# The keys' shift put into the PSUM bank by ScalarE instead of by a product

## The diff under test

From the third tile on, ScalarE copies the row of key shifts, spread over all 128 rows in the new tile `k_shift_all`, into the tile's key bank (`begin_keys`), and TensorE's products add to what stands there; the product of `two_rows` and `k_shift` is made for the first two tiles only. TensorE waits for the new semaphore `keys_begun` in place of `kd_ready`, for which ScalarE now waits. The first tile's correction of `k_shift` on VectorE waits for both of ScalarE's copies. `sum_squares` writes the squares over the rows that it reads, and the tile `squares` is gone. The load of `x_own` counts on `rows_loaded` and has no semaphore of its own.

```diff
--- before.py
+++ after.py
@@ -194,7 +194,6 @@
     assert xn_place[5][1] == xn_place[0][1] + 5 * 4 * D
     xs = buf("xs", [P, D], START, TAIL)
     xr = buf("xr_s", [P, D], START, TAIL)
-    squares = buf("squares", [P, D], START, TAIL, BF16)
     diag = buf("diag", [P, P], START, TAIL)
     nearer = diag
     gk_bias = buf("gk_bias", [P, DK], START, TAIL)
@@ -220,6 +219,7 @@
     kw_hi, kw_lo = [a for a, _ in kw_place[0::2]], [a for a, _ in kw_place[1::2]]
     two_rows = buf("two_rows", [P, P], START, TAIL, F32R)
     k_shift = buf("k_shift", [P, DK], START, TAIL, F32R)
+    k_shift_all = buf("k_shift_all", [P, DK], START, TAIL)
     m_part = [buf(f"m_part{s}", [P, DK], START, TAIL) for s in range(2)]
 
 
@@ -324,8 +324,8 @@
     sums_ready = sem("sums_ready")
     ada_step, ada_summed, ada_columns, ada_rowed, row_copied, shift_turned, scale_step = (sem(n) for n in (
         "ada_step", "ada_summed", "ada_columns", "ada_rowed", "row_copied", "shift_turned", "scale_step"))
-    lr_shift_done, lr_shift_ready, k_shift_done, k_shift_hi, k_shift_ready = (sem(n) for n in (
-        "lr_shift_done", "lr_shift_ready", "k_shift_done", "k_shift_hi", "k_shift_ready"))
+    lr_shift_done, lr_shift_ready, k_shift_done, k_shift_hi, k_shift_ready, keys_begun = (sem(n) for n in (
+        "lr_shift_done", "lr_shift_ready", "k_shift_done", "k_shift_hi", "k_shift_ready", "keys_begun"))
     xs_loaded, xr_loaded = sem("xs_loaded"), sem("xr_loaded")
     xt_loaded = [sem(f"xt_loaded{s}") for s in range(2)]
     ssq_ready, rms_logged, rms_rough, rms_step, rstd_ready, diag_ready, rb_ready = (sem(n) for n in (
@@ -367,8 +367,8 @@
     rows_loaded, gate_ready = sem("rows_loaded"), sem("gate_ready")
     merged_ready, merged_hi_ready, merged_split = (sem(n) for n in (
         "merged_ready", "merged_hi_ready", "merged_split"))
-    x_own_loaded, fin_ss_ready, fin_sum, fin_logged, fin_rough, fin_step, fin_rstd, fin_gated, fin_ready, out_stored = (sem(n) for n in (
-        "x_own_loaded", "fin_ss_ready", "fin_sum", "fin_logged", "fin_rough", "fin_step", "fin_rstd", "fin_gated", "fin_ready", "out_stored"))
+    fin_ss_ready, fin_sum, fin_logged, fin_rough, fin_step, fin_rstd, fin_gated, fin_ready, out_stored = (sem(n) for n in (
+        "fin_ss_ready", "fin_sum", "fin_logged", "fin_rough", "fin_step", "fin_rstd", "fin_gated", "fin_ready", "out_stored"))
 
     ENGINES = 3
     PE_LAST = {TAIL: (m_done, PRODUCTS), KEYS: (item_done, ITEM_AT["z1", 1] + 1), QUERIES: (item_done, ITEM_AT["q", 1] + 1),
@@ -558,7 +558,7 @@
                 load_chunk(n)
                 if CHUNKS[n] == ("wpg", 0):
                     begin_stage(sp, Y_GLA)
-                    sp.dma_start(x_own[:, :, :], xr_d[FAR:FAR + UN].rearrange("u p n -> p u n")).then_inc(x_own_loaded, 16)
+                    sp.dma_start(x_own[:, :, :], xr_d[FAR:FAR + UN].rearrange("u p n -> p u n")).then_inc(rows_loaded, 16)
             sp.wait_ge(fin_ready, 2)
             sp.dma_start(out_d[0], fin[:, 0, :]).then_inc(out_stored, 16)
             for half in range(2):
@@ -633,14 +633,19 @@
                 for k in tiles:
                     if t == 0:
                         pe.wait_ge(wk_ready, k + 1)
-                    pe.matmul(bank, h_hi[t % 2][:, k, :], wk_hi[:, k, :], start=(k == 0), stop=False)
-                    pe.matmul(bank, h_hi[t % 2][:, k, :], wk_lo[:, k, :], start=False, stop=False)
-                    pe.matmul(bank, h_lo[t % 2][:, k, :], wk_hi[:, k, :], start=False, stop=False)
+                    on = t >= 2
+                    pe.matmul(bank, h_hi[t % 2][:, k, :], wk_hi[:, k, :], start=(k == 0 and not on), stop=False, skip_group_check=on)
+                    pe.matmul(bank, h_hi[t % 2][:, k, :], wk_lo[:, k, :], start=False, stop=False, skip_group_check=on)
+                    last = pe.matmul(bank, h_lo[t % 2][:, k, :], wk_hi[:, k, :], start=False, stop=(on and k == KT - 1), skip_group_check=on)
+                    if on and k == KT - 1:
+                        last.then_inc(k_done, 1)
 
             def keys(t, tiles=range(KT)):
                 if t >= 2:
-                    pe.wait_ge(kd_ready, t - 1)
+                    pe.wait_ge(keys_begun, t - 1)
                 keys_of(t, tiles)
+                if t >= 2:
+                    return
                 bank = ps[:, K_BANK[t % 2]]
                 if t == 0:
                     pe.wait_ge(k_shift_ready, 1)
@@ -775,7 +780,7 @@
             keys(1)
             low_rank(2)
             spread_rstd(3)
-            pe.wait_ge(kd_ready, 1)
+            pe.wait_ge(keys_begun, 1)
             keys_of(2, range(4))
             suffix(1)
             gate_logits(2)
@@ -965,7 +970,7 @@
                 act.wait_ge(xs_loaded, 16 * t + 16)
                 if t >= 1:
                     act.wait_ge(ssq_ready, t)
-                act.activation(squares[0:w, :], xs[0:w, :], ACT.Square, accum_out=ssq[0:w, t:t + 1]).then_inc(ssq_ready, 1)
+                act.activation(xs[0:w, :], xs[0:w, :], ACT.Square, accum_out=ssq[0:w, t:t + 1]).then_inc(ssq_ready, 1)
                 if t % 2 or t == HALO_TILE:
                     act.wait_ge(ssq_ready, t + 1)
                     pair = slice(t - t % 2, t + 1)
@@ -1022,6 +1027,13 @@
                 elif t == 0:
                     act.wait_ge(k_shift_done, 3)
                 act.activation(kw_hi[t % KW][:, :], dec[t % 2][:, :], ACT.Copy).then_inc(kw_hi_ready, 1)
+
+            def begin_keys(t):
+
+                act.wait_ge(kd_ready, t - 1)
+                if t == 2:
+                    act.wait_ge(k_shift_hi, 2)
+                act.activation(ps[:, K_BANK[t % 2]], k_shift_all[:, :], ACT.Copy).then_inc(keys_begun, 1)
 
             def split_wk(tiles):
                 for k in tiles:
@@ -1119,12 +1131,14 @@
             split_xn(0)
             act.wait_ge(k_shift_done, 3)
             act.activation(k_shift[:, :], ps[:, M_BANK[1]], ACT.Copy).then_inc(k_shift_hi, 1)
+            act.activation(k_shift_all[:, :], ps[:, M_BANK[1]], ACT.Copy).then_inc(k_shift_hi, 1)
             split_h(2)
             log_abs(1)
             log_exp(1)
             decay(0)
             log_ln(1)
             split_kw(0)
+            begin_keys(2)
             log_hi(1)
             split_gk(1)
             split_xn(1)
@@ -1135,6 +1149,7 @@
             log_abs(2)
             log_exp(2)
             split_kw(1)
+            begin_keys(3)
             log_ln(2)
             sum_squares(5)
             log_hi(2)
@@ -1156,6 +1171,7 @@
                     if it >= 2:
                         split_kw(it - 1)
                     log_ln(it)
+                    begin_keys(it + 1)
                     sum_squares(it + 4)
                     log_hi(it)
                     for n in before[1:]:
@@ -1573,7 +1590,7 @@
             diagonal(2)
             split_rows(0)
             norm_xt(2)
-            dve.wait_ge(k_shift_hi, 1)
+            dve.wait_ge(k_shift_hi, 2)
             dve.tensor_tensor(k_shift[low, :], ps[low, M_BANK[1]], k_shift[low, :].bitcast(F32), ALU.subtract).then_inc(k_shift_ready, 1)
             add_bias(1)
             split_h(2)
@@ -1908,7 +1925,7 @@
                                   ALU.subtract).then_inc(merged_split, 1)
             split_chunk(CHUNK_AT["wo", 1])
 
-            dve.wait_ge(rows_loaded, 32)
+            dve.wait_ge(rows_loaded, 48)
             for j in range(2):
                 n = ITEM_AT["gate", j]
                 cols = slice(512 * j, 512 * j + 512)
@@ -1932,7 +1949,7 @@
             dve.wait_ge(fin_sum, 1)
             dve.tensor_scalar(fin_part[:, :], fin_part[:, :], 1.0 / D, EPS, ALU.mult, ALU.add).then_inc(fin_sum, 1)
             dve.wait_ge(fin_sum, 2)
-            dve.wait_ge(x_own_loaded, 16)
+            dve.wait_ge(rows_loaded, 48)
 
             def mean_and_gated(tl):
```

## The program it belongs to

```python
ada = jax.nn.silu(c) @ w_ada[l] + b_ada[l]
shift, scale, gate = jnp.split(ada[:, None, :], 3, axis=-1)
h = rms_norm(x, g_pre[l]) * (1.0 + scale) + shift
proj = h @ w_in[l]
(p_in, p_gate, q, k, v, gla_gate, lr_f, lr_b, bg_pool, bg_gla) = jnp.split(proj, split_idx, axis=-1)
...
la_f = jax.nn.log_sigmoid(lr_f @ gk_up_fwd[l] + gk_bias_fwd[l]) / GLA_GATE_NORMALIZER
...
k_end = k * jnp.exp(cum[:, :, -1:] - cum)
chunk_kv = jnp.einsum('bnjhd,bnjhv->nbhdv', k_end, v)      # the states, carried over all chunks
...
merged = jax.nn.sigmoid(bg_pool) * y_pool + jax.nn.sigmoid(bg_gla) * y_gla
x = x + gate * rms_norm(merged @ w_out[l], g_post[l])
```

## Where the time went without the edit

| | before |
|---|---|
| time, median of 3 runs | 576.04 us (574.54 to 582.5) |
| profiled execution, slowest core (its own time is given as this span) | 574.8 us |
| spans of the eight cores in it | 567.5 to 574.8 us |
| PE busy | 524.3 us, 91%, 3364 instructions |
| DVE busy | 416.2 us, 72%, 604 |
| ACT busy | 327.2 us, 57%, 509 |
| POOL busy | 183.9 us, 32%, 143 |
| 160 to 210 us of the span: PE, DVE, ACT busy | 49.15, 43.28, 35.70 us of 50.00, PE clock 1.00 |
| 210 to 260 us | 46.28, 39.40, 39.84 us of 50.00, PE clock 0.97 |

### One profiled run, no edit

One profiled execution on the slowest core, in us unless ns is written; L12 is line 12 of the kernel. 1 busy time (PEld: TensorE's weight loads), 2 busy tenths in 40 slices (PEclk: granted clock), 3 DMA queues, 4 the chain that ended last, 5 costly groups with the idle time before them and its releaser, 6 DMA issues.

```text
span 574.8 us, 10486 instructions; the slowest of 8 cores (567.5 to 574.8 us)
## 1 busy us (share of the span) xinstructions
PE 524.3 (91%) x3364; PEld 461.9 (80%) x3364; DVE 416.2 (72%) x604; ACT 327.2 (57%) x509; POOL 183.9 (32%) x143
## 2 busy tenths in 40 slices
PE   2699896999999999967889898999999999999995
PEld 0256584878787878756689898999999999999995
DVE  0556774979898989769798989667545568667865
ACT  2225673868685868492685825356666736434352
POOL 1015011546463636355790725495000000000000
PEclk9797997999999999999999999999999999999998
DMA  7997417333333332372224341553334667797501
GB/s 223 338 330 221 135 39 217 129 128 130 129 129 128 129 128 98 111 243 74 73 78 144 113 145 62 174 206 139 99 129 147 221 186 255 229 322 272 194 11 74
DMA packets 19830, 91.03 MB, mean 158 GB/s; under 512 B 3248, under 2 KB 3248, under 8 KB 12992
## 3 DMA queue, kind: packets, MB, share of 16 engines
q1 hardware_dynamic: 18912, 85.12, 43.9%
q0 software_dynamic: 576, 4.19, 2.1%
q10 hardware_dynamic: 288, 1.05, 0.6%
HBM read 89.30 MB, written 1.05 MB: 157 GB/s over the span
## 4 chain that ended last, share of the span: by engine, by line
PE 69%; DVE 10%; ACT 7%; issue 6%; DMA 4%; POOL 1%; DVEq 1%; ACTq 1%; POOLq 0%; SPq 0%
PE ps L709 11%; PE ps L711 11%; PE ps L710 11%; PE ps L636 4%; PE ps L637 4%; PE ps L638 4%; PE ps L687 4%; PE ps L689 3%; PE ps L688 3%; PE ps L586 2%; DMA xs<-xr 2%; PE ps L628 2%; DVE w_lo L1486 2%; DMA xt<-xt 2%; DVE m_lo L1650 1%
## 5 line engine op out<-in xcount | busy, mean ns | idle before, releaser
L1486 DVE TENSOR_TENSOR w_lo<-stage,w_hi 128x1024 fp32r<-128x1024 f32 x82 | 111.3, 1373 | 47.2 <-ACT w_hi L1045 47.2
L1045 ACT ACTIVATE w_hi<-stage 128x1024 fp32r<-128x1024 f32 x82 | 85.4, 1056 | 93.6 <-PE ps L711 90.9
L709 PE MATMUL ps<-h_own_hi,w_hi 128*128 128x256 f32 (+1 forms) x384 | 110.0, 286 | 4.0 <-DVE w_lo L1486 4.0
L710 PE MATMUL ps<-h_own_lo,w_hi 128*128 128x256 f32 (+1 forms) x384 | 108.6, 283 | 0.0
L711 PE MATMUL ps<-h_own_hi,w_lo 128*128 128x256 f32 (+1 forms) x384 | 108.4, 282 | 0.0
L2015 POOL TENSOR_TENSOR m_sum<-m_sum,m_part 128x512 f32<-128x512 f32 x56 | 74.2, 1338 | 99.0 <-ACT m_part L1057 98.9
L709 PEld LDWEIGHTS ps<-h_own_hi,w_hi 128*128 128x128 f32 x384 | 72.5, 189 | 5.1 <-issue 4.9
L711 PEld LDWEIGHTS ps<-h_own_hi,w_lo 128*128 128x128 f32 x384 | 72.6, 189 | 0.0
L710 PEld LDWEIGHTS ps<-h_own_lo,w_hi 128*128 128x128 f32 x384 | 72.2, 188 | 0.3 <-issue 0.2
L687 PE MATMUL ps<-kw_hi,xn_hi 128*128 128x512 f32 x112 | 46.1, 412 | 10.3 <-ACT m_part L1057 8.0
L1057 ACT ACTIVATE m_part<-ps,scale_bwd 128x512 f32<-128x512 f32 x56 | 38.1, 682 | 25.2 <-DVE m_sum L1501 21.8
(11 more groups left out here) (265 smaller groups left out, 1371.6 us busy)
## 6 DMA issues: line engine op xcount, KB each, us to landing
stage<-chunks SPq DMA_DIRECT2D x41, 1024.0 KB, 5.8
xs<-xr SPq DMA_DIRECT2D x17, 512.0 KB, 4.4
ada_w<-ada SPq DMA_DIRECT2D x8, 1024.0 KB, 14.6
xt<-xt SPq DMA_DIRECT2D x16, 512.0 KB, 5.7
xr_s<-xr SPq DMA_DIRECT2D x13, 512.0 KB, 3.4
gate_w<-ada POOLq DMA_DIRECT2D x4, 1024.0 KB, 6.4
gk_in<-gk SPq DMA_DIRECT2D x9, 256.0 KB, 5.8
wk_in<-wk SPq DMA_DIRECT2D x4, 512.0 KB, 24.0
```

Of the source, the lines that this page charges most:

```text
L709: pe.matmul(bank, lhs[0], rhs[0], start=first, stop=False)
L710: pe.matmul(bank, lhs[0], rhs[1], start=False, stop=False)
L1045: act.activation(w_hi[w_slot(n)][:, :, cols], stage[n % STAGES][:, :, cols], ACT.Copy).then_inc(chunk_hi, 1)
L1486: dve.tensor_tensor(w_lo[w_slot(n)][:, :, cols], stage[n % STAGES][:, :, cols], w_hi[w_slot(n)][:, :, cols].bitcast(F32), ALU.subtract).th ...
```

## Timing with the edit

The kernel needs nearly the same time, 0.46% more.

The changed kernel took 578.52 us (median of 22 runs), the kernel before in the same comparison 575.82 us (22 runs): ratio 1.0046, 95% interval 1.0029 to 1.0062. By the ratio it is slower by about 2.65 us, well inside 2% and clear of the noise. The forecast was 575.5 us with a range up to 578.0 us. Some executions show a lower granted clock on the cores of one die and take longer; the ratios leave them out (7 of 13 runs of the kernel with the odd write late), and the first series of the kernel with the product put back, where 5 of 7 runs were such, is set aside (ratio 1.0122) for a second one.

The account below looks back on a forecast made before the run. TensorE was taken to set the pace: 576.0 - 2.8 (products left out) + 3.2 (odd-round waits) = 576.4 us if all paid, 573.2 us if none. Most was expected paid: 575.5 us, range 572.5 to 578.0 us.

Parts of the forecast that it names:

- TensorE sets the pace: Stage of the change: TensorE hardly pauses, so leaving out the key shift product in twelve tiles saves 2.8 us.
- the even rounds hide the write: Even rounds on ScalarE: the 0.57 us write is hidden, as ScalarE waits 2.04 us for VectorE's la before la_hi.
- a new wait for ScalarE's share in the odd rounds: TensorE's product needing the bank ScalarE's share reads: waits about 0.65 us in each of five odd rounds, 3.2 us.
- the 0.25 us estimated: Odd rounds: estimated hand-over from the end of ScalarE's share, about 190.8 us, to TensorE going on at 191.05 us.
- 576.4 us if paid in full: Whole kernel: forecast time if every odd round pays its new wait in full; 573.2 us if none does.
- The side case of the forecast: Strongest slow case: later shares also push VectorE, each pair of tiles loses another 0.5 us; 579 us, still within 2%.
- the start, the squares written over the rows and the merged semaphore change nothing: Extra shift copy at the start (0.6 us) falls into gaps; squares and last load's semaphore change no order that matters.

Follow-up runs that it names:

- the kernel with the odd write late: Changed kernel with ScalarE's write of the odd rounds moved behind the second share of its products; ratio to before 0.9981 (0.9952 to 1.0011).
- the kernel with the product put back: Changed kernel with TensorE's key shift product put back beside ScalarE's writes; second series 581.06 us against 576.79 us before, ratio 1.0061.

## Review

### Why the prediction was wrong

**The main cause.** The change costs time because ScalarE's write of the key shift in the odd rounds stands ahead of la_hi (ScalarE's half of the split log decays) and of ScalarE's next share of the state products, in a loop that sets the pace of the far tiles: suffix product on TensorE, ScalarE's odd round up to la_hi and the share, the lists of VectorE and GpSimd up to kw_lo (VectorE's half of the split decayed keys), four of the eight state products on TensorE and back to the next suffix product. On one core, the stretch from the suffix product to VectorE's step behind la_hi grew from 7.53 to 8.05 us, and the other stretches stayed (12.13, 1.05 and 7.38 us before; 12.13, 1.04 and 7.32 us after). Two tiles took 28.04 us before and 28.57 us with the write (medians over eight cores). Five pairs lose 0.53 us each, 2.65 us, the whole of the measured ratio of 1.0046 (1.0029 to 1.0062). With only this write moved behind la_hi and two shares, two tiles took 28.04 us and the ratio was 0.9981 (0.9952 to 1.0011).

**That TensorE sets the pace, so that the product is worth 12 x 0.23 = 2.8 us: wrong, and this is the step that failed.** With the product left out of the kernel before and nothing in its place, two tiles took 28.04 us as before and the ratio was 0.9989 (0.9971 to 1.0008). Its 0.23 us were rightly read as the spacing of starts, but TensorE handed them back as a longer wait for kw_lo in the even round: 0.2 us before, put down to issue, and 0.65 us without the product. The products of the keys run beside the part of the loop that ScalarE, GpSimd and VectorE hold. Busy shares hid this. These are the busy times of 160 to 210 us before, core 3, in the order span, PE, PEld, DVE, ACT, POOL, PE clock, DMA share, GB/s:

```profile
160.00:210.00 50.00, 49.15 (x230) 40.16 (x229) 43.28 (x67) 35.70 (x61) 29.75 (x24) 1.00 0.42 143
```

PE reads 98%, and its records overlap (starts 0.23 us apart, 0.39 us long). The Trainium skill, Perfetto Trace Analysis, section Identifying the Most-Contended Engine, says that matmul busy time is not a good measure of how close a kernel is to its limit, and that the share of the weight loads is to be used, among others, while occupancy serves for VectorE. Here that share is 80% (PEld, 40.16 of 50 us), beside VectorE's 87% (43.28 of 50 us). The two are not on one scale: in the same rows a weight load takes 0.19 us of the 0.227 us between the starts of two products, so a TensorE without a pause would show some 83% (an estimate from these rows), and 80% leaves it little slack. No engine's share named the limit.

**That the even rounds hide the write: right.** There la_hi waited 2.04 us for VectorE before and 1.55 us after, and with only the odd rounds' write moved nothing of the loss was left.

**That TensorE gets a new wait for ScalarE's share in the odd rounds: right in kind, somewhat smaller, but not the thing that costs.** The forecast had 0.65 us for each; the trace has 0.48 us (0.62 us between two starts that were 0.14 us apart). The write held ScalarE for 0.52 us, not 0.57 us, and the hand-over from the share's end to the product took 0.14 us, not the 0.25 us estimated. The forecast then charged these waits against the 2.8 us of the product, 576.4 us if paid in full. In truth neither term counts for itself: for a pair the trace shows 2 x 0.23 us less work, 0.48 us of new wait in the odd round and some 0.5 us more wait for kw_lo in the even round, together 0.5 us more, which is the one write in the loop.

**The range.** It ended at 578.0 us, and the time was 578.52 us. The side case of the forecast (the later shares also push VectorE, each pair loses 0.5 us, 579 us) had nearly the right price and, as far as the rows show, the right way. The write delays la_hi and the share behind it by the same 0.52 us. The share sets GpSimd's list going, and VectorE's steps end with GpSimd's: in the changed kernel one 128x2 step of VectorE (L437) lasted 1.07 us and ended at 197.55 us, GpSimd's additions at 197.53 us. And behind la_lo, its own first step after la_hi, VectorE waited 0.37 us for TensorE before and not at all after (medians), yet kw_lo started 12.13 us after la_lo in both. No run moved la_hi and the share apart, so which of them binds is read from rows and not shown by a run. The forecast left this case outside its range, with VectorE at 87% busy.

**That the start, the squares written over the rows and the merged semaphore change nothing: right as far as the runs show.** The kernel with only the odd rounds' write moved has all three of them, and its ratio was 0.9981 (0.9952 to 1.0011). None of the three was tried alone.

### What to carry to other kernels

Before pricing work that is taken off the busiest engine, look for a loop: follow one steady-state period from an instruction through the engines that hand work on. The distances of starts around any such round add up to the period, so the sum is no test. The test is whether each hand-over is a wait, and whether the work in question can be left out without a change of the period. Here leaving the product out left 28.04 us at 28.04 us. The signs in the trace before were small: TensorE idle for 0.20 us, listed as issue, ahead of the product that needs kw_lo, VectorE waiting 0.25 us for la_hi, ScalarE 1.71 us for the suffix product. Work moved to another engine should go where that engine waits anyway: the same write cost 0.53 us a pair ahead of la_hi and nothing in ScalarE's wait for GpSimd. Where two branches are within half a microsecond, taking out one only uncovers the other: with VectorE's inverse root moved behind kw_lo two tiles took 28.14 us, with the write moved 28.04 us, and with both 27.62 us.

### What the hardware showed that was not expected

VectorE's small steps of the inverse root look dear and are not. L437 on a 128x2 tile took 1.07 us in the changed kernel and 0.16 us in the run that moved the inverse root behind kw_lo; in exchange kw_lo (128x512) took 1.78 us instead of 0.69 us. Counted from la_lo it started 12.13 - 9.98 = 2.15 us earlier, but ended only 1.06 us earlier. Timelines of POOL, core 3, in the changed kernel and in the one with the inverse root late:

```profile
194.98 2.55 POOL L2032 TENSOR_TENSOR m_sum<-m_sum,m_part 128x512 f32<-128x512 f32 x2
```

```profile
192.66 3.53 POOL L2031 TENSOR_TENSOR m_sum<-m_sum,m_part 128x512 f32<-128x512 f32 x2
```

The long L437 ends at 197.55 us, and GpSimd's additions at 197.53 us; the short one starts at 196.99 us, when GpSimd had been idle since 196.19 us. And the two additions that took 2.55 us took 3.53 us beside the moved list. So the two engines hold each other up, and moving an instruction hands the wait to its neighbour. This lock-step is a part of the loop that sets the pace here. The Trainium skill, SBUF — State Buffer, section Who interferes with whom, says that a VectorE instruction with two SBUF inputs contends with a GpSimd instruction that reads SBUF, and that the later one is blocked; L437, kw_lo and GpSimd's additions are of those kinds, and these rows agree. That it was this port and nothing else was not tried by itself.
